# Hybrid diffusion layer: a merge product, the last gated product and the early FFN products take other places in the order

## The diff under test

Four orders change; the same products, sums and taps are computed. In the recurrent blocks the second of the four `merge1p` (tokens 512 to 1023) is issued ahead of the fourth gate product. The sum of the two scans and the gated product of block 7 are done in halves of 1024 tokens, and the second merge's first products wait for the first half alone; two more of its gate projections are issued ahead of this wait. The first 16 sigmoids of the second merge go to another buffer (`yn[0]`) and don't wait for the gated product. In the FFN's chunks up to the tenth step, `product` is issued after one tap of the step instead of after up to four.

```diff
-        sgl = [acc[0][:, 0:512], acc[0][:, 512:1024]]
+        sgl = [b[:, o:o + 512] for b in (acc[0], yn[0]) for o in (0, 512)]
...
-        s_ylru = count("s_ylru", [(n, 1) for n in range(7)] + [(7, 0), (7, 1)])
+        s_ylru = count("s_ylru", [(n, 1) for n in range(7)] + [(7, i) for i in R4])
...
                     merge1p(n, 0)
                     gates(n, 1, 0)
                     merge1g(n, 1)
+                    merge1p(n, 1)
                     gates(n, 1, 1)
-                    merge1p(n, 1)
                 merge1g(n, 2)
...
             merge2_left(3, range(7))
-            e.wait_ge(*s_ylru.last)
+            for j in (4, 5):
+                t, oc = tl_keys[j]
+                e.wait_ge(*d_wl[oc][1])
+                proj(("c2g", t, oc), s_sig2[t, oc], 2 * (j % 2) + 1, wl[oc][1], hx[:, t])
+            e.wait_ge(*s_ylru[7, 1])
             for j in R4:
                 merge2_left(j, [7])

             def merge2(t, oc):
                 b = 2 * (at_l[t, oc] % 2)
-                if t == 0:
-                    e.wait_ge(*d_wl[oc][1])
-                proj(("c2g", t, oc), s_sig2[t, oc], b + 1, wl[oc][1], hx[:, t])
+                if at_l[t, oc] > 5:
+                    if t == 0:
+                        e.wait_ge(*d_wl[oc][1])
+                    proj(("c2g", t, oc), s_sig2[t, oc], b + 1, wl[oc][1], hx[:, t])
+                if t > 1:
+                    e.wait_ge(*s_ylru.last)
                 out = open_bank(("c2l", t, oc), s_tl[t, oc], b)
...
                 if j == 0:
-                    e.wait_ge(*s_ylru.last)
+                    e.wait_ge(pe_done, full["gate", 7, 1, 1, 2, 0])
                 if j > 1:
                     e.wait_ge(*s_tl[tl_keys[j - 2]])
-                e.activation(out=sgl[j % 2], in_=b, func=AF.Tanh, scale=0.5).then_inc(*s_sig2.tick((t, oc)))
+                if j == 16:
+                    e.wait_ge(*s_ylru.last)
+                e.activation(out=sgl[j % 2 if j > 15 else 2 + j % 2], in_=b, func=AF.Tanh, scale=0.5).then_inc(*s_sig2.tick((t, oc)))
...
-            both(7)
-            gated(7)
+            for h in R2:
+                at, tok = slice(CT + 1024 * h, CT + 1024 * h + 1024), slice(1024 * h, 1024 * h + 1024)
+                if h == 0:
+                    e.wait_ge(*s_scan[7, 3])
+                    e.wait_ge(*d_gel[7])
+                e.tensor_tensor(out=m2[1][:, at], in0=m2[0][:, at], in1=m2[1][:, at], op=ALU.add).then_inc(*s_ylru.tick((7, 2 * h)))
+                e.wait_ge(*s_ylru[7, 2 * h])
+                e.tensor_tensor(out=ylru3[:, 7, tok], in0=m2[1][:, at], in1=gel[:, tok], op=ALU.mult).then_inc(*s_ylru.tick((7, 2 * h + 1)))
...
                 if j > 1:
                     e.wait_ge(*s_m[tl_keys[j - 2]])
-                e.scalar_tensor_tensor(out=tl[p], in0=sgl[p], scalar=1.0, ...
+                elif j == 0:
+                    e.wait_ge(*s_ylru.last)
+                e.scalar_tensor_tensor(out=tl[p], in0=sgl[p if j > 15 else 2 + p], scalar=1.0, ...
...
                     if q == 3 and u > 10:
                         product(u - 2)
+                    if q == 0 and 1 < u <= 10:
+                        product(u - 2)
                     if u < 48 and q < len(early(u)):
                         tap(u, early(u)[q])
                     if q == 1:
-                        if 1 < u <= 10:
-                            product(u - 2)
                         if 1 <= u < 7:
                             gain1(9 + u)
```

More of the change, by code:

```diff
@@ L1377, in scan1 @@
                                          op0=ALU.mult, op1=ALU.add).then_inc(*s_scan.tick((n, 2 + h)))
-            def both(n):
-                e.wait_ge(*s_scan[n, 3])
-                e.tensor_tensor(out=m2[1][:, CT:TT], in0=m2[0][:, CT:TT], in1=m2[1][:, CT:TT], op=ALU.add).then_inc(*s_ylru.tick((n, 0)))
             def gated(n):
[L1384 to L1387, removed]
+                e.wait_ge(*d_both[n, 1])
                 e.wait_ge(*d_gel[n])
@@ L1447, in sums2 @@
                     e.wait_ge(*s_m[tl_keys[j - 2]])
-                e.scalar_tensor_tensor(out=tl[p], in0=sgl[p], scalar=1.0, in1=ps[bank["c2l", t, oc]], op0=ALU.add, op1=ALU.mult).then_inc(*s_tl.tick((t, oc)))
+                elif j == 0:
+                    e.wait_ge(*s_ylru.last)
+                e.scalar_tensor_tensor(out=tl[p], in0=sgl[p if j > 15 else 2 + p], scalar=1.0, in1=ps[bank["c2l", t, oc]], op0=ALU.add, op1=ALU.mult).then_inc(*s_tl.tick((t, oc)))
                 e.wait_ge(*d_t1[j % 4][t, oc])
```

## The program it belongs to

```python
# per batch element: 2048 latent tokens, 256 context tokens, D = 1024
u_pool, u_lru, u_gate, g_pool, g_lru = split(h @ w_in)       # h = modulated rmsnorm(x)
xc  = dwconv1d(u_lru)                                        # 4 taps
# per direction: r, i = sigmoid(xc @ w_a + b_a), sigmoid(xc @ w_x + b_x)   (8 blocks of 128 channels)
#   a = exp(-8 * r * softplus(-lambda));  b = sqrt(1 - a^2) * i * xc;  h_t = a_t * h_(t-1) + b_t
y_lru = (h_forward + h_backward) * gelu(u_gate)
y_pool = pool_mixer(u_pool)
m = sigmoid(g_pool) * (y_pool @ w_proj_pool) + sigmoid(g_lru) * (y_lru @ w_proj_lru)
x = x + ga1 * rmsnorm(m @ w_out)
g, u = split(modulated_rmsnorm(x) @ w_up)                    # 3072 channels each
x = x + ga2 * rmsnorm((gelu(dwconv3x3(g)) * u) @ w_down)
```

## Baseline

| what | value |
|---|---|
| time, median of 3 runs | 1299.49 us |
| the profiled execution's own time | 1300.88 us |
| its span on the slowest core | 1299.3 us |
| TensorE busy | 1187.1 us (91%) |
| VectorE busy | 959.0 us (74%) |
| ScalarE busy | 685.5 us (53%) |
| GpSimd busy | 227.6 us (18%) |
| mean granted TensorE clock, slowest core | 0.967 |
| TensorE waiting for L1495 (FFN product) before L797 | 14.5 us |
| TensorE waiting for L1029 (gate evictions) before L643 | 27.8 us |
| TensorE waiting for L1389 (gated product) before L730 | 8.7 us |

### Its profile

How to read it: one execution, slowest core, us unless ns; L and a number is a source line. 1 busy time by engine, 2 the same in 40 slices (tenths; PEclk the granted TensorE clock), 3 DMA queues, 4 the chain that set the end, 5 groups by cost and what they waited for, 6 DMA issues and landing times.

```text
span 1299.3 us, 17665 instructions; the slowest of 8 cores (1283.0 to 1299.3 us)
## 1 busy us (share of the span) xinstructions
PE 1187.1 (91%) x5634; PEld 550.0 (42%) x5634; DVE 959.0 (74%) x790; ACT 685.5 (53%) x889; POOL 227.6 (18%) x386
## 2 busy tenths in 40 slices
PE   6889999887999988799998887999989999999997
PEld 1543444343444433344544443455534444444443
DVE  0589897466988888734546988998889999999222
ACT  1662334876999999114555766555554444443111
POOL 0121100010011111101113342211112233221000
PEclk9899999998999999899999997999989999999999
DMA  8947342735566474993435567886476777775231
GB/s 279 312 120 178 90 106 74 186 82 138 142 158 150 119 146 114 192 221 122 139 127 111 134 146 137 128 158 113 68 126 110 117 119 125 122 125 115 63 112 69
DMA packets 71144, 175.18 MB, mean 135 GB/s; under 512 B 14080, under 2 KB 15504, under 8 KB 69008
## 3 DMA queue, kind: packets, MB, share of 16 engines
q0 software_dynamic: 35168, 77.09, 38.0%
q1 hardware_dynamic: 28976, 95.40, 21.7%
q10 hardware_dynamic: 6912, 1.58, 0.6%
HBM read 166.42 MB, written 34.35 MB: 155 GB/s over the span
## 4 chain that ended last, share of the span: by engine, by line
PE 68%; DMA 8%; issue 7%; DVE 7%; ACT 7%; SPq 2%; POOL 1%; ACTq 0%; DVEq 0%; POOLq 0%
PE psum L816 12%; PE psum L782 11%; PE psum L797 11%; PE psum L480 11%; PE psum L623 4%; PE psum L654 3%; DMA arena<-t1S 3%; PE psum L764 3%; PE psum L634 2%; PE psum L754 2%; PE psum L808 2%; DMA arena<-xtok 1%; DMA arena<-arena 1%; ACT arena L1138 1%; PE psum L643 1%
## 5 line engine op out<-in xcount | busy, mean ns | idle before, releaser
L1482 DVE SCALAR_TENSOR_TENSOR arena<-arena 128x1024 f32<-128x1024 f32 x322 | 394.5, 1279 | 22.1 <-DMA arena<-arena 9.6
L480 PE MATMUL psum<-arena 128*128 128x512 bf16 x1024 | 237.0, 384 | 3.0 <-ACT arena L1052 3.0
L797 PE MATMUL psum<-arena 128*128 128x512 bf16 x768 | 175.9, 383 | 14.6 <-DVE arena L1495 14.5
L782 PE MATMUL psum<-arena 128*128 128x512 bf16 x768 | 178.1, 386 | 7.0 <-ACT arena L1161 3.6
L816 PE MATMUL psum<-arena 128*128 128x512 bf16 x768 | 168.4, 379 | 0.8 <-DVE arena L1505 0.8
L480 PEld LDWEIGHTS psum<-arena 128*128 128x128 bf16 x1024 | 100.7, 99 | 123.8 <-issue 13.0
L782 PEld LDWEIGHTS psum<-arena 128*128 128x128 bf16 x768 | 75.9, 100 | 100.0 <-issue 16.2
L797 PEld LDWEIGHTS psum<-arena 128*128 128x128 bf16 x768 | 74.0, 98 | 103.3 <-issue 19.7
L816 PEld LDWEIGHTS psum<-arena 128*128 128x128 bf16 x768 | 75.1, 98 | 91.6 <-issue 1.2
L1158 ACT ACTIVATE arena<-psum 128x1024 f32<-128x1024 f32 x48 | 49.1, 1023 | 87.7 <-PE psum L782 53.8
L1029 ACT ACTIVATE arena<-psum,arena 128x1024 f32<-128x1024 f32 (+1 forms) x96 | 79.2, 910 | 18.2 <-DVE arena L1367 10.6
(11 more groups left out here) (138 smaller groups left out, 1706.8 us busy)
## 6 DMA issues: line engine op xcount, KB each, us to landing
arena<-wup POOLq DMA_DIRECT2D x96, 256.0 KB, 6.8
arena<-xtok SPq DMA_DIRECT2D x32, 512.0 KB, 17.7
arena<-arena POOLq DMA_DIRECT2D x30, 512.0 KB, 5.5
arena<-wmod SPq DMA_DIRECT2D x24, 512.0 KB, 13.5
arena<-win POOLq DMA_DIRECT2D x40, 256.0 KB, 6.0
gelS<-arena SPq DMA_DIRECT2D x8, 1024.0 KB, 8.1
arena<-wmodt SPq DMA_DIRECT2D x16, 512.0 KB, 8.6
arena<-gelS SPq DMA_DIRECT2D x8, 1024.0 KB, 6.7
```

The lines of the kernel that those rows point to most:

```text
L480: i = e.matmul(out, wt[:, k * 128:(k + 1) * 128], src[:, k, :], start=k == 0, stop=k == 7)
L782: m = e.matmul(rows(out, 128), wgb[u % 3][:, k * 128:(k + 1) * 128], hf4[:, t0 + 4 * p:t0 + 4 * p + 4, k, :], start=k == 0, stop=k == 7)
L797: m = e.matmul(rows(out, 128), wub[u % 3][:, k * 128:(k + 1) * 128], hf4[:, t0 + 4 * p:t0 + 4 * p + 4, k, :], start=k == 0, stop=k == 7)
L1482: e.scalar_tensor_tensor(out=rows(sums_of(u), 64), in0=gp3s[u % 3][:, dy:dy + 16, dx:dx + 64], scalar=V("ffn_conv_w", t * 24 + j), in1=row ...
```

## Measured

Run time stayed within half a per cent, down by 0.4%.

| | before | after |
|---|---|---|
| time, median | 1298.84 us | 1293.82 us |
| ratio to before, 95% interval | | 0.996 [0.9945, 0.9975] |
| span of the slowest core | 1299.3 us | 1290.3 us |
| mean span of the 8 cores | 1292.5 us | 1287.2 us |
| TensorE waiting for L1029/L1036 (gate evictions) before L643 | 27.8 us | 9.0 us |

The account below looks back on a forecast made before the run. Three places, each bound by something else: ScalarE closing the blocks' cycle, loads after the handover, the loop through ScalarE in early FFN chunks. 10 + 1 + 2 = 13 us, 1299.5 to 1286.5 us; predicted 1287 us, range 1277 to 1298.

Parts of the forecast that it names:

- The blocks' term: Recurrent blocks: merge product ahead of the fourth gate saves 1.0 to 2.0 us a block, likeliest 1.4; 10 us in seven.
- ScalarE closes the cycle: Recurrent blocks: ScalarE's square roots, scaled input and scans close the cycle, so not all of VectorE's 3 us reaches the end.
- The handover's term: Handover to the second merge: TensorE gets 5.8 us ahead, of which 1 us remains as a saving.
- the 5 that it gave back: Second merge: 5 of TensorE's 5.8 us lost again, as VectorE waits 6.32 us for a load of the stored first half.
- The FFN's term: FFN chunks: product ahead of up to three taps takes away TensorE's wait of 1.54 us a chunk; 2 us gained in all.
- the first chunks may gain 2 to 4 us, the later ones lose 1 us: FFN: gain in the first chunks, less a loss in later ones on a GELU that isn't ready; 2 us in all.
- strongest way to the other side: FFN product waits for its GELU in ten early chunks, holding up taps, 1.3 us each; blocks save nothing: 1312 us.

## Looking back

### Why the prediction was wrong: the direction held, the size was more than twice too large

The main cause of the measured 5 us is the merge product issued ahead of the fourth gate in the recurrent blocks: alone it took the kernel from 1298.6 to 1293.03 us, and it shortened blocks 1 to 7 by 6.4 us (237.1 to 230.7 us, mean of 8 cores). It did so by way of TensorE's clock: before, the granted clock fell in most passes of a block and made a pass 1.7 us longer; after, it fell in none. The FFN part of the change gave 2 to 3 us of this back. Forecast were 12 us.

**The blocks' term was mis-sized, and its reason was not the one at work: 10 us forecast, 6.4 measured.** The prediction read one block, in which TensorE waited 2.14 us for the gate's banks and VectorE 3.73 us for the merge product. It held that the product, put ahead, would fill TensorE's wait and start the sum on VectorE 3 us sooner, that 1.4 us of this would reach the end, and that seven blocks would give it seven times. The sum did start sooner, 3.3 instead of 6.8 us after the end of the scan. But the block that was read was one in which the granted clock had fallen, to 0.58 on average behind the wait. There the eight matmuls of the product took 3.29 us, and the block took 34.1 us. On another core of the same execution, behind a wait of 1.91 us for the same banks, the clock stayed at 1.00, the same eight matmuls took 1.89 us, and the block took 32.4 us, as long as with the product ahead. The Trainium skill (TensorE: Matmul & The Clock Gate, "What's actually happening") says that the clock has two states, 1.2 and 2.4 GHz, by how busy the engine has been; this trace agrees as to the levels (its records hold the shares 0.5 and 1.0 alone).

Over blocks 2 to 5 and 8 cores, 21 of 32 passes had the fallen clock and took 33.8 to 34.2 us, and 11 had it whole and took 32.4 us; with the product ahead all 32 had it whole and took 32.4 us, three of them up to 0.4 us more. In all seven kernels with the product ahead the clock held in every pass of blocks 1 to 7. Where the clock held before, VectorE still waited 2.01 us for the product, and moving the product saved nothing. Twenty-one passes of 1.68 us, shared among 8 cores, are 4.4 us a core; blocks 2 to 5 gained 4.2. Another 0.4 us is block 6, which shows the same two kinds, and 1.9 us is block 1 (40.3 to 38.4 us), where other things differ too and the clock's part wasn't separated. So the term of 1.4 us a block failed twice: the prediction put nothing for the clock, which was all of the saving in blocks 2 to 5, and it counted seven equal blocks where a third of the passes, and block 7 on every core, had nothing to give. That 1.4 us lay near the 1.5 us that the block it read gained in the mean (33.9 to 32.4 us) was luck. Why the moved product keeps the clock up isn't shown beyond the wait that it shortens, from about 2 us to 1.0.

**That ScalarE closes the cycle was right, and it is now shown.** It holds for more than the prediction took it for: with the clock whole it leaves the moved product nothing to save. From the end of one backward scan ScalarE works 16 us without a gap to the first square root, then VectorE 16 us to the end of the next scan. When one sum of 0.68 us was moved from behind the scan to ahead of its last half, which took away TensorE's waits for that sum (7.5 us over the blocks), the blocks got 3.9 us longer in total, 33.1 us each in place of 32.4. TensorE's waits there aren't what a block costs. The prediction did miss that the moved product needs the bank that this sum frees, so that it starts a microsecond later than it assumed; that costs nothing.

**The handover's term was right in the main: 1 us forecast, 0 to 0.5 measured.** TensorE's wait for the last gated product fell from 8.7 to 3.1 us, and the second merge still ended at the same distance from the last scan (155.4 before, 155.3 us after). The prediction's reason, that VectorE's loads of the stored first half come when they did, accounts for 2.5 to 3 us of the 5 that it gave back: with these loads cut to an eighth, the handover's part of the change shortened this stretch from 154.7 to 151.7 us, and with the loads whole from 155.6 to 155.1. The other 2 to 3 us were lost earlier. TensorE began the products that need the gated result with a lead of 5.6 us; by the end of the products of the second merge's sixth sum it was 3.1 us: it had waited 1.82 us for the first sum on VectorE, and the granted clock of this stretch was 0.71 after and 0.82 before.

**The FFN's term had the wrong sign: 2 us gained forecast, 2.3 us lost measured.** The step that failed is "the first chunks may gain 2 to 4 us, the later ones lose 1 us". The same paragraph had noted that the loop through ScalarE binds the first chunks, as VectorE waited 1.06 us for it; from that the gain there is zero, and it was zero: with the product moved in steps 2 to 7 alone the stretch took 170.7 us, with none moved 170.5. The loss was sized at one tap, 1.3 us. It is three taps in one place: at step 8 the GELU of chunk 6 came no sooner for the product's earlier place (8.5 us ahead of the kernel before, as all around it), and VectorE, which then stood 4.85 us before the product in place of 1.33 us, held back three taps that had run in that time before. The difference is 3.5 us, and the last tap of chunk 7 lost exactly that of its lead (8.5 to 5.0 us). The Trainium skill (Perfetto Trace Analysis, "Tensor Engine Instruction (MATMUL, LD_WEIGHTS)") says that VectorE's execution queue is strictly first in, first out; the trace agrees: the six taps that follow run behind the product that waited 4.85 us, none ahead of it. With the product put back, this stretch was 3.1 us shorter than after (170.5 against 173.6 us). The prediction had this mechanism as its strongest way to the other side, with about the right price for a tap (1.3 us against 1.26 in the trace), and gave it too little of the sum.

By stretches the change itself is worth 6.4 + 0.1 - 2.3 - 0.3 = 3.9 us; another 1.4 us of the profiled difference lie in the stretch ahead of the blocks, which it doesn't touch and which differs from run to run. The timed kernels alone, at 0.996, 0.995 and 0.9939 with intervals that overlap, don't order the variants of the FFN product; the stretches do.

### What to carry to other kernels

Before a saving is multiplied by the number of loop passes, measure every pass, on every core, with the granted clock beside it: the shortest pass shows the floor, and the sum of what stands above it is all that can be had. If the long passes are those with the lower clock, it is the clock that has to be won, and a wait in the timeline is no measure of it. Moving an instruction ahead on an in-order engine is free only where its inputs are there already; read for each pass when the producer ends, and price the rest as what stands behind it. And where a loop runs through two other engines, TensorE's waits in it are a result and not a cost: taking one away moves it to the next instruction.

### What the runs showed of the hardware that was not expected

After nearly the same wait for the same banks TensorE's clock fell in one pass and not in another. In block 5 of the kernel before it fell on one core behind a wait of 2.14 us (0.58 from 436 to 439 us) and stayed at 1.00 on another behind 1.91 us. In block 3 it fell on one core behind 1.91 us and stayed on another behind the same 1.91 us, and in block 6 it stayed on one core behind 2.14 us. In block 7 it stayed behind 2.30 us (at 501.1 us; the eight matmuls behind the gate took 1.89 us). So the length of the wait alone doesn't decide it; what does, no run here shows. In the kernel after, with 1.0 us waited in blocks 3 to 6 and up to 1.5 us in blocks 1 and 7, it stayed in every pass of blocks 1 to 7 on all 8 cores. A fall cost a block 1.7 us; of this 1.4 us stood in the eight matmuls of one product (3.29 against 1.89 us).
